# Gating the experts' sums: DVE takes the gate multiply and the add into h for all four token tiles

## The diff under test

DVE multiplies each of the four tiles by `g2b` and adds it to `h` right after that tile's six row additions. POOL's loop for tiles 0 to 2 is gone; two semaphores are folded into one. POOL's queue goes from the last scatter straight to what stood behind its loop.

```diff
@@ the semaphores
-               ... "hfin": TT - 1, "hlast": 1, "n_var": TT, "n_std": TT, "gated": TT - 1,
+               ... "hfin": TT, "n_var": TT, "n_std": TT,
@@ POOL, experts(l)
                 run_blocks(pool, last, step)
                 scatter(1, last, True)
 
-                pool.wait_ge(g2_in, 16 * (l + 1))
-                for t in range(TT - 1):
-                    pool.wait_ge(s["comb"], at(l, "comb", TOPK * (t + 1)))
-                    nc.gpsimd.tensor_tensor(acc[:, t, :], acc[:, t, :], g2b[:, :], ALU.mult).then_inc(s["gated"], 1)
-                    pool.wait_ge(s["gated"], at(l, "gated", t + 1))
-                    nc.gpsimd.tensor_tensor(h[:, t, :], h[:, t, :], acc[:, t, :], ALU.add).then_inc(s["hfin"], 1)
 
             experts(0)
             load_ffn_rows(1)
-            pool.wait_ge(L["hlast"][0], 1)
+            pool.wait_ge(L["hfin"][0], TT)
             load_row(1, G2, g2b, g2_in)
             experts(1)
@@ ACT, next_norm(l)
                 for t in range(TT):
-                    name = "hfin" if t + 1 < TT else "hlast"
-                    act.wait_ge(s[name], at(l, name, t % (TT - 1) + 1))
+                    act.wait_ge(s["hfin"], at(l, "hfin", t + 1))
@@ DVE, experts(l)
                 dve.wait_ge(s["ye0"], cn.tile(TT - 1))
+                dve.wait_ge(g2_in, 16 * (l + 1))
                 for t in range(TT):
                     for k in range(TOPK):
                         ...
                         V.scalar_tensor_tensor(acc[:, t, :], yl[:, t % 2, k, :], wts[:, t, k:k + 1], acc[:, t, :], ALU.mult, ALU.add).then_inc(s["comb"], 1)
                         dve.wait_ge(s["comb"], at(l, "comb", TOPK * t + k + 1))
+                    link(V.tensor_tensor(acc[:, t, :], acc[:, t, :], g2b[:, :], ALU.mult))
+                    V.tensor_tensor(h[:, t, :], h[:, t, :], acc[:, t, :], ALU.add).then_inc(s["hfin"], 1)
                     if t:
                         variance(t - 1)
 
-                dve.wait_ge(g2_in, 16 * (l + 1))
-                link(V.tensor_tensor(acc[:, TT - 1, :], acc[:, TT - 1, :], g2b[:, :], ALU.mult))
-                V.tensor_tensor(h[:, TT - 1, :], h[:, TT - 1, :], acc[:, TT - 1, :], ALU.add).then_inc(s["hlast"], 1)
                 variance(TT - 1)
```

More of the change, by code:

```diff
@@ L264, in build @@
                "rk_in": 1, "rk_ps": 1, "places": 1, "hot": 2 * TT * TOPK, "hot_used": TT * TOPK, "tables": 4, "be_ps": 1, "rconst_in": 32,
-               "rw_hi": 1, "rw_lo": 1, "fT_hi": KC, "comb": TT * TOPK, "hfin": TT - 1, "hlast": 1, "n_var": TT, "n_std": TT, "gated": TT - 1,
+               "rw_hi": 1, "rw_lo": 1, "fT_hi": KC, "comb": TT * TOPK, "hfin": TT, "n_var": TT, "n_std": TT,
                **{f"yl_in{b}{part}": 16 * TT // 2 for b in range(2) for part in range(2)}}
```

## The computation

```python
def rmsnorm(x, w):
    y = x * lax.rsqrt(jnp.mean(x * x, axis=-1, keepdims=True) + EPS)
    return y * w

for i in range(DEPTH):                      # DEPTH = 2
    ...
    h = h + g1 * y                          # mixer of the layer
    f = modulate(rmsnorm(h, norm_ffn_w[i]), sh2, sc2)
    h = h + g2 * moe_ffn(f, *moe_args)      # 64 experts, 6 per token, + shared
return rmsnorm(h, final_norm_w)
```

## Where the time went without the edit

| | |
|---|---|
| time, median of 3 | 2197.64 us (2195.64 to 2199.49) |
| profiled execution | 2198.09 us, span 2196.3 us |
| busy, share of the span | PE 88%, DVE 75%, ACT 59%, POOL 23% |
| DVE row additions of line 1557, both layers | 48, median 1285 ns |
| gate multiply of one tile | POOL 2338 ns, DVE 1212 ns (medians) |
| addition to h of one tile | POOL 3197 ns, DVE 1224 ns (medians) |
| layer 0: first row addition to the end of the last tile's h | 1166.59 to 1213.20 us |
| layer 0: PE's next matmul (transposes of the new norm) | 1217.84 us |
| layer 1: first row addition to the end of DVE's last operation | 2139.25 to 2193.20 us |

### One profiled run, no edit

How to read it: one execution, slowest core, us unless ns; L and a number is a source line. 1 busy time by engine, 2 the same in 40 slices (tenths; PEclk the granted TensorE clock), 3 DMA queues, 4 the chain that set the end, 5 groups by cost and what they waited for, 6 DMA issues and landing times.

```text
span 2196.3 us, 31763 instructions
## 1 busy us (share of the span) xinstructions
PE 1930.8 (88%) x8950; PEld 1478.0 (67%) x8950; DVE 1637.3 (75%) x2170; ACT 1296.7 (59%) x1930; POOL 502.0 (23%) x614
## 2 busy tenths in 40 slices
PE   3988999887999999999990799977999999999960
PEld 1534555366888888888870587466888888888850
DVE  0105896456999999999987443366999999999968
ACT  2203334123888888888871321023888888888851
POOL 3000001021333333333323000021333333333313
PEclk8999999988999999999995799988999999999985
DMA  6424555016999999999988231025999999999955
GB/s 253 139 76 193 192 192 202 33 78 237 362 379 386 390 378 370 375 373 367 379 312 308 87 87 29 7 95 202 366 366 369 387 398 388 384 382 385 367 196 215
DMA packets 186145, 586.55 MB, mean 267 GB/s; under 512 B 41317, under 2 KB 75189, under 8 KB 160880
## 3 DMA queue, kind: packets, MB, share of 16 engines
q1 hardware_dynamic: 145664, 529.52, 64.8%
q0 software_dynamic: 40432, 56.40, 7.1%
HBM read 597.20 MB, written 74.55 MB: 306 GB/s over the span
## 4 chain that ended last, share of the span: by engine, by line
PE 84%; DVE 10%; ACT 2%; DMA 2%; issue 1%; POOL 0%; SPq 0%; DVEq 0%; ACTq 0%; POOLq 0%
PE pp L640 19%; PE pp L642 19%; PE pp L641 19%; PE pp L932 5%; PE pp L817 5%; DVE acc L1557 4%; PE pp L711 3%; PE pp L791 2%; PE pp L652 2%; PE pp L764 1%; PE pp L876 1%; PE pp L695 1%; PE pp L784 1%; PE pp L917 1%; DMA hc<-in_ctx 1%
## 5 line engine op out<-in xcount | busy, mean ns | idle before, releaser
L1389 DVE TENSOR_TENSOR wl<-adaw,wh 128x1024 fp32r<-128x1024 f32 x520 | 613.5, 1220 | 42.0 <-ACT wh L1094 41.4
L1094 ACT ACTIVATE wh<-adaw 128x1024 fp32r<-128x1024 f32 x532 | 541.0, 1086 | 12.9 <-PE pp L642 12.9
L640 PE MATMUL pp<-wh,xTh 128*128 128x512 f32 x1040 | 419.7, 404 | 8.2 <-DVE wl L1389 8.2
L641 PE MATMUL pp<-wl,xTh 128*128 128x512 f32 x1040 | 409.0, 393 | 0.0
L642 PE MATMUL pp<-wh,xTl 128*128 128x512 f32 x1040 | 408.3, 393 | 0.0
L1389 DVE TENSOR_TENSOR wl<-raw,wh 128x1024 fp32r<-128x1024 f32 x260 | 307.1, 1222 | 39.0 <-ACT wh L1094 38.8
L604 POOL DMA_INDIRECT rows_of_experts<-yo,yid x130 | 133.3, 1026 | 718.6 <-ACT yo L1146 707.1
L1094 ACT ACTIVATE wh<-raw 128x1024 fp32r<-128x1024 f32 x260 | 263.7, 1082 | 0.0
L640 PE MATMUL pp<-wh,hTh 128*128 128x512 f32 x552 | 231.9, 420 | 18.9 <-DVE hTl L1402 10.0
L640 PEld LDWEIGHTS pp<-wh,xTh 128*128 128x128 f32 x1040 | 198.4, 191 | 46.4 <-issue 4.3
L642 PEld LDWEIGHTS pp<-wh,xTl 128*128 128x128 f32 x1040 | 197.0, 189 | 42.2
(11 more groups left out here) (285 smaller groups left out, 2675.1 us busy)
## 6 DMA issues: line engine op xcount, KB each, us to landing
adaw<-in_exp_w_gate SPq DMA_DIRECT2D x195, 512.0 KB, 5.4
adaw<-in_exp_w_up SPq DMA_DIRECT2D x195, 512.0 KB, 6.8
adaw<-in_exp_w_down SPq DMA_DIRECT2D x65, 1024.0 KB, 7.4
raw<-in_exp_w_down SPq DMA_DIRECT2D x65, 1024.0 KB, 7.4
adaw<-in_ada_w SPq DMA_DIRECT2D x22, 2048.0 KB, 7.4
raw<-in_exp_w_gate SPq DMA_DIRECT2D x65, 512.0 KB, 4.8
raw<-in_exp_w_up SPq DMA_DIRECT2D x65, 512.0 KB, 6.8
yl<-rows_of_experts SPq DMA_DIRECT2D x16, 1536.0 KB, 9.7
```

Source lines behind the costliest of these rows:

```text
L640: mmul(o, lh, rh, start=start, stop=False)
L641: mmul(o, lh, rl, start=False, stop=False)
L1094: nc.scalar.activation(wh[:, u, cols], raw(r)[:, cols], ACT.Copy).then_inc(s["whd" if u == 2 else "whg"], 1)
L1389: ins = V.tensor_tensor(wl[:, u, cols], raw(r)[:, cols], wh[:, u, cols].bitcast(f32), ALU.subtract)
```

## A guess before measuring

The prediction took DVE to set the end of the sums, with PE standing still. Gains of 4.3 us (layer 0) and 4.7 us (layer 1) less 1 us gave about 8 us: 2189.5 us, range 2185.5 to 2193.5.

## On the chip

New time over old: 0.9971, so close to no change.

The changed kernel takes 2192.17 us, the median of 10 runs (2189.08 to 2194.24), against 2199.0 us (2195.64 to 2200.0, 10 runs) for the kernel before. The ratio is 0.9971, with a 95% interval of 0.9961 to 0.9981: faster by 0.29%, about 6.4 us (4.2 to 8.6 us by the interval). The profiled execution took 2193.14 us.

What follows compares the result with a forecast made beforehand.

Steps and rivals of the forecast that it cites:

- POOL's help is not free: Layers' sums: DVE is held up while POOL's tensor operation runs; a tile beside both POOL operations loses 3.85 us.
- The gain in the two layers' sums: DVE's path through the sums: losses removed less new work on DVE save 4.3 us in layer 0, 4.7 in layer 1.
- the named losses: Layer 1's sums: 3.6 to 3.9 us lost per tile beside POOL, three tiles, against 2.45 us new DVE work each.
- The loads that start early: Layer 0: POOL's three 512 KB loads start near 1158 and share DMA engines with the first expert rows; about 1 us lost.
- I take about 1 us of delay: Layer 0 only: delay of expert rows DVE waits for, from 3.6 us of load traffic starting some 2 us ahead.
- the head start: Layer 0: POOL's three loads start some 2 us ahead of the expert rows, lowering the delay taken from their 3.6 us.
- The total: Whole kernel: layer 0's 4.3 us plus layer 1's 4.7 less 1 for the early loads, about 8 us faster.
- The way to the other side: Both layers' sums: expert-row loads, not POOL, lengthen row additions; kernel ends near 2212 us; slower given 0.04 overall.

## Looking back

### Why the prediction was right on the direction and the size, and where it missed

**The cause.** The kernel is faster because POOL's tensor operations had kept DVE waiting, for longer than DVE needs to do the same work. In layer 0 the eighteen row additions of tiles 1 to 3, which ran beside POOL, took 11.7 us longer than eighteen undisturbed ones; the three multiplies and three additions that DVE took over cost 7.3 us. The difference is the 4.4 us by which the stretch from the first row addition to PE's next matmul shrank (51.25 to 46.84 us). A run that gave POOL six such operations again, in layer 1, on rows that nothing else touched, made that layer's sums 11.1 us longer (48.63 to 59.71 us) and took 2203.96 us against 2192.17. So it is POOL's operation as such, not the tile it works on and not the row loads.

**POOL's help is not free: held.** The prediction read from the long row additions that each tile beside POOL's two operations loses 3.85 us; the changed kernel shows every one of the 48 back at 1.265 to 1.286 us, where the longest had been 3.36 us. That DVE waits until POOL's operation ends, and does not merely slow down, is seen in the start and end times: in the kernel before, all twelve DVE operations that started beside one of POOL's ended 1.08 us behind it, whether they had started 0.2 or 1.2 us after it. The Trainium skill, "SBUF — State Buffer", section "Who interferes with whom", states this rule: a DVE instruction with two SBUF inputs and a GpSimd instruction that reads SBUF contend, and the one that comes second waits for the other's end. The trace agrees: 3.24 us instead of 1.285 for the row addition, and 0.16 us as ever for a reciprocal with one input.

**The gain in the two layers' sums: held in layer 0, a little small and not fully explained in layer 1.** Forecast 4.3 us, measured 4.41 us in layer 0. Forecast 4.7 us, measured 5.32 us in layer 1. The losses that the prediction named for layer 1, 3.6 to 3.9 us in each of three tiles, less three times 2.45 us of new work, give at most 4.4 us and about 3.8 us with the rows it read; what the rest of its 4.7 us was, it did not say. Of the measured 5.32 us, 1.3 us have nothing to do with POOL: the change also puts the last tile's gate ahead of the scaling of the tile before it, so that ACT's square runs behind that scaling. With that order undone alone, layer 1's sums took 49.93 us instead of 48.63. The other 4.0 us are near the 3.8 us of the named losses. The prediction did not name the order as a source.

**The loads that start early: seen, and sized three times too small.** The step that failed is "I take about 1 us of delay". With POOL's work gone, its queue issues three loads of 512 KB some 46 us sooner, and the first expert rows of layer 0 land later: DVE's first addition starts 9.97 us after their issue instead of 6.67, a loss of 3.3 us. Holding the loads back in the changed kernel brought the 6.70 us back, and the time to 2188.29 us; moving the loads alone in the kernel before made it 10.17 us and the kernel slower, 2201.84 us against 2198.18 (ratio 1.0014, interval 1.0005 to 1.0023). The price of the traffic, 3.6 us at 430 GB/s, was about right; the credit for the head start was not. The prediction's own figures, 3.6 us less 2 us, leave 1.6 us and not 1, and the head start was worth less than 2 us: POOL's loads moved only 0.34 MB of their 1.57 MB between 1160.0 us and 1161.38 us, when the rows' first packet would have started had it come 0.97 us after the issue as before. From the rows' issue to 1164.4 us, 4.0 us, the 16 engines moved POOL's 1.28 MB and nothing of the rows. So 3.0 of the 3.3 us are the rows standing behind POOL's loads, and 0.3 us fall behind their first packet. The Trainium skill, "DMA: Bandwidth & Descriptors", section "Issuing engines are not separate DMA queues", says that loads from different engines run on the same 16 DMA engines and interleave. The trace agrees on the shared engines, but it shows little interleaving here: once the rows' packets had started, only 0.19 MB of POOL's were left to go between 2.31 MB of theirs. Why POOL's packets were served first stays open.

**The total.** 4.41 + 5.32 - 3.30 is 6.43 us, against a forecast of 8: the loss is 2.3 us larger than forecast, and layer 1's gain, 0.6 us larger, hides part of that. The measured ratio of 0.9971 on 2199.0 us is 6.4 us. The forecast time of 2189.5 us is 2.7 us below the measured 2192.17, within the stated 2185.5 to 2193.5 us; 1.4 us of these 2.7 are the starting point, as the forecast counted from 2197.64 us, the median of the first 3 runs, and the 10 runs have 2199.0. The loss to the early loads is three quarters of layer 0's gain, and it can be had: with the loads held back the ratio is 0.9958 (0.9945 to 0.9972), whose interval overlaps the changed kernel's, but the trace shows the 3.3 us back in their place.

**The way to the other side.** The case for a slower kernel, 2212 us, was that the long row additions came from the loads of expert rows beside them and would stay long. The loads are still there, and all 48 additions take 1.286 us or less.

### What to carry to other kernels

Before giving an elementwise operation to POOL to relieve DVE, look at single DVE instructions beside it in the trace: where they end at a fixed time after POOL's operation ends, however early they started, DVE is paying for the help (here about 2 us per POOL operation, for work that DVE does in 1.22 us). When work is taken off an engine's queue, list what stood behind it there and when that now starts: three loads nobody was waiting for took back 3.3 us by landing in front of ones that DVE waited for. And separate the order of operations from their placement; 1.3 us of this gain was order alone.

### What was unexpected in the hardware

The hold-up goes both ways. POOL's multiply took 2.34 us when it came first but 3.36 us when a DVE row addition was already running, and its addition to h, which always found one running, 3.20 us. With a DVE addition ending at 1189.8 us and POOL's addition at 1192.02, POOL's own part is about 2.2 us, an estimate from these two times: the two engines took turns, each row addition of 1.285 us becoming 3.24, each POOL operation that found one running gaining about 1 us. The lengths of POOL's operations in such a profile are therefore no measure of what they would take alone; no run here has them alone.

Loads that are issued 1.84 us earlier can be served almost whole before the next queue's first packet: of POOL's 1.57 MB (three loads that spread one row of 4 KB over 128 partitions each) 1.38 MB had gone when the first packet of the expert rows started, 4.0 us after their issue. And a burst of loads starts below its rate: with the engines at a share of 1.00, these loads moved 211 GB/s in one stretch of 2 us and 389 GB/s in the next, and the expert rows, alone, 129 and then 442 GB/s. A forecast of what an early load takes from its neighbour should count nearly all its bytes, less the few that it moves before the neighbour's first packet.
